# Two staging buffers for expert weights, with a copy to their homes by GpSimd, in a mixture-of-experts layer

**Profile.** One profiled execution on the slowest core, in us unless ns is written; L12 is line 12 of the kernel. 1 busy time (PEld: TensorE's weight loads), 2 busy tenths in 40 slices (PEclk: granted clock), 3 DMA queues, 4 the chain that ended last, 5 costly groups with the idle time before them and its releaser, 6 DMA issues.

```text
span 1590.2 us, 25123 instructions
## 1 busy us (share of the span) xinstructions
PE 1491.1 (94%) x8022; PEld 690.3 (43%) x8023; DVE 515.5 (32%) x1106; ACT 298.9 (19%) x492; POOL 409.3 (26%) x2384
## 2 busy tenths in 40 slices
PE   7999999999999999989899988999998899999898
PEld 5677776676676533222233322223332233322233
DVE  4665323234562452212222221222222222322233
ACT  3224222132410211101111110111111111111123
POOL 1321202012101224422424232333333233423300
PEclk9999999999999999999999999999999999999999
DMA  5234221225584859999969999979999988999971
GB/s 181 103 112 140 95 79 54 85 76 177 184 259 154 324 222 429 428 429 429 429 288 429 429 428 429 428 302 430 429 429 429 428 356 375 429 429 429 428 272 34
DMA packets 72034, 477.64 MB, mean 300 GB/s; under 512 B 7530, under 2 KB 18339, under 8 KB 47331
## 3 DMA queue, kind: packets, MB, share of 16 engines
q1 hardware_dynamic: 68982, 466.99, 71.8%
q0 software_dynamic: 2480, 8.98, 2.0%
q10 hardware_dynamic: 528, 1.05, 0.2%
HBM read 470.12 MB, written 6.62 MB: 300 GB/s over the span
## 4 chain that ended last, share of the span: by engine, by line
PE 61%; DMA 33%; DVE 3%; ACT 2%; issue 1%; POOL 0%; SPq 0%; DVEq 0%; ACTq 0%; POOLq 0%
PE ps L662 59%; DMA arena<-in_moe_w 32%; PE ps L1121 1%; DMA arena<-in_w_in 1%; DVE arena L1651 1%; DMA arena<-in_state_delta 1%; DVE arena L1568 0%; DVE arena L1648 0%; ACT arena L1313 0%; DVE arena L1713 0%; DMA arena<-in_x_prompt 0%; PE ps L855 0%; DVE arena L1652 0%; PE ps L795 0%; PE ps L1183 0%
## 5 line engine op out<-in xcount | busy, mean ns | idle before, releaser
L662 PE MATMUL ps<-arena 128*64 128x512 f32 (+11 forms) x7678 | 1447.0, 461 | 82.2 <-DMA arena<-in_moe_w 72.3
L662 PEld LDWEIGHTS ps<-arena 128*64 128x64 f32 (+7 forms) x7678 | 648.4, 144 | 870.4 <-issue 555.0
L652 POOL COPY arena<-arena 128x8 f32 x2240 | 317.5, 207 | 657.1 <-issue 657.1
L1933 DVE TENSOR_SCALAR arena<-ps 128x512 f32<-128x512 f32 x35 | 24.2, 692 | 377.6 <-PE ps L662 377.6
L1439 ACT ACTIVATE arena<-arena 128x512 f32<-128x512 f32 x35 | 22.0, 630 | 418.6 <-DVE arena L1933 418.6
L1444 ACT ACTIVATE arena<-ps,arena 128x512 bf16<-128x512 f32 x35 | 24.0, 687 | 271.4 <-PE ps L662 263.3
L1952 DVE SCALAR_TENSOR_TENSOR arena<-ps,arena 128x512 f32<-128x512 f32 x35 | 26.3, 752 | 115.8 <-ACT arena L1444 115.8
L1947 DVE SCALAR_TENSOR_TENSOR arena<-ps,arena 128x320 f32<-128x320 f32 x35 | 17.2, 491 | 109.6 <-PE ps L662 109.5
L1439 ACT ACT_TABLE_LOAD x35 | 44.9, 1283 | 10.3 <-DVEq L1911 9.7
L1441 ACT ACTIVATE arena<-ps 128x512 f32<-128x512 f32 x35 | 20.9, 597 | 104.4 <-PE ps L1121 104.4
L587 POOL TENSOR_TENSOR arena<-arena 128x1024 f32<-128x1024 f32 (+1 forms) x3 | 6.0, 1990 | 118.8 <-ACT arena L1334 118.8
(11 more groups left out here) (287 smaller groups left out, 648.3 us busy)
## 6 DMA issues: line engine op xcount, KB each, us to landing
arena<-in_moe_w SPq DMA_DIRECT2D x192, 2048.0 KB, 23.1
arena<-in_w_in SPq DMA_DIRECT2D x15, 2048.0 KB, 10.9
arena<-in_state_delta POOLq DMA_DIRECT2D x16, 512.0 KB, 6.5
arena<-in_w_proj_a SPq DMA_DIRECT2D x2, 2048.0 KB, 11.4
out_sd_s<-arena SPq DMA_DIRECT2D x8, 512.0 KB, 5.7
arena<-in_w_proj_b SPq DMA_DIRECT2D x2, 2048.0 KB, 10.8
arena<-in_w_out SPq DMA_DIRECT2D x2, 2048.0 KB, 8.1
arena<-in_ple_gate_w SPq DMA_DIRECT2D x2, 2048.0 KB, 26.9
```

What stands on the lines that cost most here:

```text
L652: m = pool.tensor_copy(xg[:, :, s0 + i:s0 + i + 1], h2T[:, :, bass.ds(token, 1)])
L662: return pe.matmul(out, lhsT, rhs, start=first, stop=last, skip_group_check=True)
L1933: TS(g_sb, ps[:, GATE_B, :], LIMIT, None, ALU.min).then_inc(sem("glu_gate_ready"), 1)
```

**Old kernel.**

- median of the runs: 1600.69 us
- the profiled execution, own time: 1592.04 us
- its span in the trace: 1590.2 us
- TensorE busy (PE): 1491.1 us, 94%
- VectorE busy (DVE): 515.5 us, 32%
- ScalarE busy (ACT): 298.9 us, 19%
- GpSimd busy (POOL): 409.3 us, 26%
- moved by DMA: 477.64 MB, mean 300 GB/s
- chain that ended last: PE 61%, DMA 33%, DVE 3%, ACT 2%
- loads of expert weights (L504) waiting for TensorE: 785.6 us in 185 waits

**Computes.**

```python
logits = h @ router_w + router_b                 # h: (320, 1024)
top_vals, top_idx = top_k(logits, 4)             # 4 of 32 experts
gates = softmax(top_vals)
# tokens sorted by expert, in blocks of one expert each; for a block of expert e:
hid = xe @ w1[e] + b1[e]                         # w1[e]: 1024 x 2048
gate = minimum(hid[:, :1024], 7); up = clip(hid[:, 1024:], -7, 7)
act = gate * sigmoid(1.702 * gate) * (up + 1)
yb = (act @ w2[e] + b2[e]) * row_gate            # w2[e]: 1024 x 1024
x = x + scatter_add(yb)
# then x += sigmoid(rmsnorm(x) @ ple_gate_w) * (p @ ple_w), and a final rmsnorm
```

**Change tried.** Two more buffers (`ring_at[6]`, `ring_at[7]`) take units 0 and 1 of the next expert while the six home buffers are in use. For every block after the first, GpSimd copies both to their home buffers; where the block has the expert of the block before, it copies the home buffer onto itself. The other four units are loaded into their homes as before. Expert 1 always comes second, so its units 0 and 1 are loaded before the routing is known. The memory of the loop is laid out anew to make room, and with it the places and the order of some small loads change (router weights, biases, `ple_w`, `ple_gate_w`).

```diff
-              ... ("later", np.arange(P)[:, None] % NE > 0), ...
+              ... ("later", np.arange(P)[:, None] % NE > 1), ...
...
+        ring_at = [region(UNIT) for _ in range(6)]
+        hT_at = region(KD * TOK)
+        qkv_at = region(FT * TOK)
+        u_at = region(KD * TOK)
+        ring_at += [hT_at + UNIT * i for i in range(3)]
...
+        wp = view(ring_at[8], 2, D)
+        b2 = view(ring_at[8] + 2 * D, D)
+        gate_halves = [view(ring_at[6 + c], KD, 512) for c in range(2)]
+        STAGED = 2
...
+            def load(at, u, src):
+                dst = view(ring_at[at], 2 if u < 4 else 4, 2 * D if u < 4 else D)
+                sp.dma_start(dst, src).then_inc(landed[uslot[u]], 16)
...
+            for u in range(STAGED):
+                sp.wait_ge(landed[uslot[u]], 16 * (before[uslot[u]] + 1))
+                load(6 + u, u, unit_src(1, u))
 
             sp.wait_ge(sem("tables_ready"), 1)
+            through = blocks_through(96)
+            for u in range(STAGED, 6):
+                sp.wait_ge(used[uslot[u]], through)
+                load(u, u, unit_src(1, u))
...
-            with sp.Fori(0, NE - 1) as e:
+            with sp.Fori(0, NE - 2) as e:
+                two_before, one_before = blocks_through(e + 96), blocks_through(e + 97)
                 for u in range(6):
-                    s = uslot[u]
-                    sp.wait_ge(used[s], through)
+                    if u < STAGED:
+                        sp.wait_ge(homed[u], two_before)
+                    else:
+                        sp.wait_ge(used[uslot[u]], one_before)
                     src = w1[bass.ds(expert * 4 + u, 1)] if u < 4 else w2[bass.ds(expert * 2 + u - 4, 1)]
-                    sp.dma_start(unit_dst(u), src.rearrange("a p k n -> p (a k) n")).then_inc(landed[s], 16)
+                    load(6 + u if u < STAGED else u, u, src.rearrange("a p k n -> p (a k) n"))
...
             # GpSimd, in its loop over the blocks, behind the gather of the block's tokens:
+                at = pool.value_load(tab[0:1, bass.ds(b, 1)], min_val=0, max_val=NE - 1)
+                moved_by = (pool.snap(place_before, min_val=0, max_val=NE - 1) + at & 1) * (6 * UNIT)
+                for u in range(STAGED):
+                    pool.wait_ge(used[uslot[u]], b)
+                    pool.wait_ge(landed[uslot[u]], at * 16 + 16 * (before[uslot[u]] + 1))
+                    pool.sem_inc(sem("gather_begun"))
+                    pool.tensor_copy(arena[:, ring_at[u]:ring_at[u] + UNIT],
+                                     arena[:, bass.ds(moved_by + ring_at[u], UNIT)]).then_inc(homed[u], 1)
+                pool.reg_mov(place_before, at)
...
             # TensorE, hidden():
-                    pe.wait_ge(landed[s], e * 16 + 16 * (before[s] + 1))
+                    if first or u >= STAGED:
+                        pe.wait_ge(landed[s], e * 16 + 16 * (before[s] + 1))
+                    else:
+                        pe.wait_ge(homed[u], b)
```

More of the change, by code:

```diff
@@ L77, in _constants @@
               ("thr", np.broadcast_to(64.0 * np.arange(1, 5)[None, :], (P, 4))),
-              ("eid", np.arange(P)[:, None] % NE), ("later", np.arange(P)[:, None] % NE > 0), ("slot_row", np.arange(P)[:, None] % SLOTS),
+              ("eid", np.arange(P)[:, None] % NE), ("later", np.arange(P)[:, None] % NE > 1), ("slot_row", np.arange(P)[:, None] % SLOTS),
               ("token", np.stack([i, 128 + i, np.where(i < 64, i, 256)], axis=1))]
@@ L100, in sem @@
             return sems[name]
-        arena_words = 53000
+        arena_words = 53192
         arena = ctx.enter_context(nc.sbuf_tensor("arena", [P, arena_words], F32))
@@ L122, in hybrid_layer @@
         UNIT = 4096
-        slot_at = [region(UNIT) for _ in range(6)]
+        ring_at = [region(UNIT) for _ in range(6)]
[3 more added lines that the diff above has]
+        ring_at += [hT_at + UNIT * i for i in range(3)]
+        after_ring = ring_at[8] + UNIT
+        spare_at = region(460)
+        slot_at = [ring_at[4], ring_at[5], ring_at[0], ring_at[1], ring_at[2], ring_at[3]]
         FRONT_SLOTS = 2
@@ L127, in hybrid_layer @@
         x_at = region(3 * D)
-        hT_at = region(KD * TOK)
-        qkv_at = region(FT * TOK)
         gate_at = region(KD * TOK)
-        u_at = region(KD * TOK)
         v_at = region(3 * D)
@@ L236, in hybrid_layer @@
         dng = colsT[:, 120:121]
[L239 to L291, removed]
@@ L292, in hybrid_layer, with within, take @@
-        Ebc = moe(P // 2).bitcast(BF16)
-        g_sb, u_sb, s_sb, a_sb = moe(512), moe(512), moe(512), moe(512)
-        actT = moe(4, P)
+        def within(at, end):
+            top = [at]
+            def take(*dims):
+                n = int(np.prod(dims))
+                v = view(top[0], *dims) if len(dims) > 1 else arena[:, top[0]:top[0] + n]
+                top[0] += n
+                assert top[0] <= end, (top[0], end)
+                return v
+            return take
+        h2T = view(gate_at, KD, TOK)
@@ new lines, in hybrid_layer @@
+        h2 = view(v_at, 3, D)
+        b12 = arena[:, v_at:v_at + 2 * D]
+        b12c = arena[:, v_at + 2 * D:v_at + 3 * D].bitcast(BF16)
+        b12s = arena[:, big_at + D:big_at + 2 * D].bitcast(BF16)
+        ptok = view(big_at + 2 * D, 3, PLE)
+        rw = view(big_at + 2 * D + 3 * PLE, KD, NE)
+        rbias = small(NE)
+        cnt = rows_in[:, 0:32]
+        keys = rows_in[:, 32:64]
+        routing = within(ring_at[8], after_ring)
+        logit = routing(3, NE)
+        top8 = routing(3, 8)
@@ new lines, in hybrid_layer @@
+        idx8 = routing(3, 8)
+        idxf = routing(3, 8)
+        gates = routing(3, 8)
+        gsum = routing(3)
+        mask = routing(3, NE)
+        gmat = routing(3, NE)
+        pos = routing(3, NE)
+        etmp = routing(3, NE)
+        chosen = routing(3 * TOPK * NE)
+        chosen_g = routing(3 * TOPK * NE)
+        logitT = routing(TOK)
+        Psel1 = routing(3, SLOTS)
+        xsel = routing(512)
+        kept = within(after_ring, spare_at + 460)
+        pT = kept(2, TOK)
+        gmT = kept(TOK)
@@ new lines, in hybrid_layer @@
+        token_ids = small(2).bitcast(BF16)
+        gate_col = small(1)
+        early = within(big_at, big_at + D)
+        posT = early(TOK)
+        PgT = early(TOK // 2).bitcast(BF16)
+        early(32)
+        xselT = early(KD, SLOTS)
+        later = within(v_at, v_at + 3 * D)
+        not_after = later(NE)
+        place = later(NE)
+        Eb = later(SLOTS)
+        Eb3 = later(SLOTS // 2).bitcast(BF16)
+        Eb3f = later(SLOTS)
+        posb = later(3, SLOTS)
+        tab = later(160).bitcast(I32)
@@ new lines, in hybrid_layer @@
+        Psel = later(3, SLOTS // 2).bitcast(BF16)
+        gated = later(TOK)
+        row_rest = later(TOK)
+        Ebc = later(P // 2).bitcast(BF16)
+        token_list = later(SLOTS).bitcast(I32)
+        xg = later(KD, SLOTS)
+        y_parts = [later(256).bitcast(BF16) for _ in range(3)]
+        looped = within(x_at, x_at + 3 * D)
+        g_sb, u_sb, s_sb, a_sb = looped(512), looped(512), looped(512), looped(512)
+        actT = looped(4, P)
+        y_rest = looped(512)
+        tail_sig = [view(ring_at[8] + 3 * D + 512 * i, 512) for i in range(2)]
@@ L295, in hybrid_layer @@
+        ple_moved = view(big_at + 512, 512)[0:64]
         xsel_by_k = xsel.rearrange("s (h m k) -> s h k m", h=2, k=2)
@@ L297, in hybrid_layer @@
         h2_by_k = h2.rearrange("s t (u p k) -> s t u k p", u=4, k=2)
[L298 to L302, removed]
         fng = view(region(D), D)
-        ptok = view(v_at + 2 * D, 3, PLE)
-        b2 = view(x_at, D)
-        pT = moe(2, TOK)
+        wp = view(ring_at[8], 2, D)
+        b2 = view(ring_at[8] + 2 * D, D)
+        gate_halves = [view(ring_at[6 + c], KD, 512) for c in range(2)]
+        STAGED = 2
         h3T = h2T
@@ L314, in hybrid_layer @@
         H3_BANKS = {2: (4,), 0: (2, 3), 1: (4, 7)}
-        ple_moved = y_rest[0:64]
-        print("margin", small_at-mo[0], "small", small_at+1100-sm[0]); assert mo[0] <= small_at, (mo[0], small_at)
         ps = ctx.enter_context(nc.psum_tensor("ps", [P, 8, 512], F32))
@@ L355, in hybrid_layer @@
         landed = [sem(f"weights_landed{s}") for s in range(6)]
+        homed = [sem(f"weights_home{u}") for u in range(2)]
         used = [sem(f"weights_used{s}") for s in range(6)]
@@ L456, in _ @@
             sp.wait_ge(sem("stored"), 16)
-            sp.dma_start(rw.rearrange("p (u k) e -> p u (k e)", k=2), t["router_w"][0].rearrange("(u p k) e -> p u (k e)", p=P, k=2)).then_inc(sem("router_in"), 16)
             sp.dma_start(rbias, t["router_b"].broadcast_to([P, NE])).then_inc(sem("router_in"), 16)
             sp.dma_start(g2_by_k.rearrange("p (u k) -> p u k", k=2), t["norm2_g"][0].rearrange("(u p k) -> p u k", p=P, k=2)).then_inc(sem("router_in"), 16)
+            for i in range(3):
+                sp.wait_ge(sem(f"S0_stored{i}"), 32)
```

(95 more changed lines are left out.)

**After the run.** The edit cost 1.7% of the run time.

The changed kernel took 1625.16 us (median of 4 runs, 1621.06 to 1631.16), the kernel before 1598.45 us in the same comparison. The ratio is 1.0171, with a 95% interval from 1.013 to 1.0212: slower by 1.7%, about 27 us. The profiled execution took 1626.88 us, its span is 1625.1 us, 35 us above that of before. About 6 of these 35 us are no cost of the change: the profiled execution of the kernel before (1592.04 us) was 6.4 us quicker than the 1598.45 us of its median.

What follows compares the result with a forecast made beforehand. The prediction took weight transfer to bound the expert loop. It summed 7 us for three holes plus 1 less 1 for GpSimd's cost, about 7 us of 1600.7, to 1594 us, range 1575 to 1606 us.

Steps and rivals of the forecast that it cites:

- The loads of weights bound the loop: Expert loop: one expert's weights take 29.3 us at 429 GB/s, TensorE's block 25 us; TensorE waits 72.3 us for weights.
- the holes: Expert loop: three stretches where loads stand still, one per expert with two blocks, holding 36.7 us together.
- Two staged units do not close a hole: At each two-block expert: unit 2 still waits, standstill falls from 12.8 to about 10.5 us, gaining 2.3 us.
- 0 to 2 us for the start: Before the loop: units 4 and 5 of expert 1 still wait for block 0's end; gain 0 to 2 us.
- GpSimd stays off the path: Each block: copies 7.6 us and gather 13 us, together 21 us, fit under 25 us; cost 0 to 1 us a hole.
- The order of the gather and the copies: On GpSimd in each block: the gather now comes after the copies, adding 0 to 1 us a hole.
- The way to the other side that was named: Expert loop: 8 us copies put the gather 7 us behind the hidden layer, widening three holes; 1612 us.
- the 39 us: Gain promised if two staged units filled 9.8 us of each hole; the forecast rejected it because the hole moves.

**Why the prediction was wrong.**

The main cause of the measured outcome, 1625.16 us in place of 1598.45: while GpSimd copies a unit of 4096 columns, which takes 3.6 us, a VectorE instruction with two SBUF operands that starts meanwhile does not end before the copy has. Where copies fell into the activation, between an expert's first projection and its second, its chain of VectorE and ScalarE steps took up to 9.8 us rather than 3.4, and TensorE, which must have used a weight buffer before the next unit is loaded into it, stood still for 36.3 us in nine waits. With the copies unchanged but held back until the activation was over, the kernel took 1595.84 us. With the same copies cut into pieces of 512 columns it took 1598.65 us. The kernel before took 1596.88 us in the comparison with these two.

- **The loads of weights bound the loop, and only the three stretches can be won in which they stand still (the holes, one for each expert with two blocks).** Right. Between the holes most slices show 427 to 431 GB/s in all five traces (413 at the least), and of the 61.9 us that TensorE waited for copies in the kernel with delayed copies, only 5.0 us at most are seen in its time (1595.84 us, against 1590.84 us with next to nothing copied).
- **Two staged units do not close a hole, because unit 2 then waits for the expert's second block: 12.8 us become about 10.5.** Right in the mechanism. With only eight of the 4096 columns copied and the rest of the move left out, so that the copies had next to no length, the three holes held 10.6, 10.4 and 10.7 us, and the kernel took 1590.84 us, 6 us less than before. The parts were off: the forecast had 7 us for the three holes and 0 to 2 us for the start, and the trace shows 3.3 us and 4.7 us, less 3.6 us that its tail was longer. That the total comes near the 7 us of the forecast is luck.
- **A copy takes an estimated 3.8 us, and with 21 us of work in a block of 25 us GpSimd stays off the path, at 0 to 1 us a hole.** This is the step that failed. The size of a copy was good (3.60 us), the conclusion was not. GpSimd's time was set against the length of a block, as if an engine off the path could only do harm by being late. It did harm by holding another engine. In the traces the three holes grew from 37 to 57 us, and the blocks came 24.1 us later around them, in place of the 2.3 us earlier a hole that were forecast. The sum had no loss in the start-up of the loop either, where the blocks came 8.1 us later. And even with the copies out of VectorE's way GpSimd was not quite off the path: whole copies behind the activation cost 5.0 us and the pieces 7.8 us over the kernel with eight columns copied, which is about what the staging was worth.
- **The order of the gather and the copies.** It was seen only as a possible delay of the gather. It also sets when the copies start: ahead of the second block of a two-block expert they wait for no landing, and start when the gather of the tokens ends, which is the start of the activation (847.34 us against 846.49 us at the first hole). So the stall comes just where the loads wait for TensorE, three times.
- **The way to the other side that was named,** copies of 8 us each that make the gather late, 1612 us, was not what happened: the copies took 3.6 us.

The Trainium skill states the mechanism on the page "SBUF — State Buffer", section "Who interferes with whom": a VectorE instruction with two SBUF inputs contends with a GpSimd instruction that reads SBUF, through ports that the two share; whoever comes first holds them for its whole instruction, and the other is blocked. The traces agree: at most 3.70 and 4.11 us for the two products with SBUF operands, 0.69 us for the two steps that read PSUM. They agree in the other direction too: the GpSimd copy that started at 1387.20 us, 0.03 us behind a product, took 4.12 us rather than 3.60. By the same section a VectorE copy can be held as well; here a copy of 64x64 elements took up to 4.06 us in place of 0.21, at places where nobody waited, and a reduction of 128x320 elements never more than 0.49 us, as that section has it for this chip.

**What to carry to other kernels.**

Before work is moved to GpSimd, look at what VectorE does in that time, not only at whether GpSimd has time left: a long GpSimd copy stops VectorE's work on two SBUF operands until it ends. Cut such a copy into short pieces, or start it at a point from which VectorE has nothing urgent; either took the whole 27 us back here. And when a buffer is added in front of a ring, ask which buffer the loads wait for next: two units more moved the wait to the third and were worth 6 us, not the 39 us that two units in each of four gaps would fill, and the copies cost 5 to 8 us again.

**What the runs showed of the hardware.**

- GpSimd's copy of 128 x 4096 float32 takes 3.60 us, of 128 x 512 it takes 0.61 us, of 128 x 8 it takes 0.19 us. Sixteen pieces took 10.0 us where two whole copies took 7.6 us (ahead of the second block of the first two-block expert). The shorter piece pays in GpSimd time for what it saves VectorE.
- A VectorE instruction that reads two SBUF operands and starts during such a copy ended 0.54 or 0.55 us after it, in all 31 instances of three products in the changed kernel. The 39 instances of four lines that read an operand from PSUM and started during a copy took 0.49 to 0.75 us, as always.
- The held instruction shows as a long one, not as idle time: VectorE's busy share rose from 32% to 38% with no new work. A mean of 1445 ns beside a median of 693 ns is the mark of it. The busy share does not tell the cost: with the copies behind the activation it was still 37%, at no loss against the kernel before.
- Behind some of TensorE's waits of 3 to 6 us the granted clock was low for a few microseconds (0.72 and 0.60 in the windows at 850 us, with a wait of 5.43 us), that is 1.2 GHz for part of the time. The kernel with delayed copies had such stretches too (0.977 in the mean, 0.966 in the changed kernel, 0.994 before), and took no longer than before. How much of the loss the lower clock makes was not measured by itself.
